# Dividing each sequence at tile 19 by the core's number, with a new preamble of loads

**Profiler page.** The page is one execution under the profiler, slowest core; times in us unless marked ns, Lnnn a source line. Parts: engine busy times, 40 slices in busy tenths (PEclk is TensorE's granted clock), DMA queues, the critical chain, the costliest instruction groups (busy, mean ns, idle before and its releaser), DMA issues.

```text
span 1485.2 us, 46847 instructions; the slowest of 8 cores (1468.2 to 1485.2 us)
## 1 busy us (share of the span) xinstructions
PE 1314.3 (88%) x18239; PEld 828.2 (56%) x18345; DVE 749.0 (50%) x1635; ACT 605.0 (41%) x1509; POOL 80.0 (5%) x125
## 2 busy tenths in 40 slices
PE   3178898899999999989999976888999999999998
PEld 1156566666676777767777754544444444444443
DVE  2325575776656667676676675684122222222222
ACT  0255444545566766757667541365110110110110
POOL 3011001210000000000000011002300000000000
PEclk9598898889899999999999985899999999999999
DMA  9996332320000000000000057369922003003002
GB/s 142 193 162 107 70 72 73 116 88 31 18 17 31 17 17 31 17 18 17 18 17 3 3 130 144 119 210 215 175 49 100 1 0 114 1 1 113 1 1 85
DMA packets 37073, 101.62 MB, mean 68 GB/s; under 512 B 6656, under 2 KB 9984, under 8 KB 35200
## 3 DMA queue, kind: packets, MB, share of 16 engines
q0 software_dynamic: 17168, 36.37, 15.5%
q1 hardware_dynamic: 19696, 62.25, 13.0%
HBM read 115.04 MB, written 19.92 MB: 91 GB/s over the span
## 4 chain that ended last, share of the span: by engine, by line
PE 78%; issue 7%; DVE 6%; DMA 4%; ACT 4%; SPq 1%; DVEq 0%; ACTq 0%
PE ps L944 21%; PE ps L712 11%; PE ps L954 10%; PE ps L729 5%; PE ps L914 4%; PE ps L800 3%; PE ps L816 3%; PE ps L814 3%; PE ps L769 2%; DMA arena<-sel 2%; PE ps L873 2%; ACT arena L994 1%; DVE arena L1283 1%; PE ps L852 1%; PE ps L839 1%
## 5 line engine op out<-in xcount | busy, mean ns | idle before, releaser
L944 PE MATMUL ps<-arena 128*128 128x512 bf16 x1380 | 305.1, 381 | 2.0 <-issue 0.5
L944 PEld LDWEIGHTS ps<-arena 128*128 128x128 bf16 x1408 | 138.2, 98 | 168.1 <-issue 3.5
L712 PE MATMUL ps<-arena 128*128 128x256 bf16 x1536 | 208.2, 288 | 17.4 <-ACT arena L994 11.4
L1108 ACT ACTIVATE arena<-ps 128x512 f32<-128x512 f32 x88 | 52.5, 597 | 361.6 <-PE ps L944 361.6
L1409 DVE TENSOR_TENSOR arena<-arena,ps 128x512 bf16<-128x512 f32 x88 | 60.5, 688 | 243.5 <-PE ps L944 243.5
L712 PEld LDWEIGHTS ps<-arena 128*128 128x128 bf16 x1536 | 149.4, 103 | 47.2 <-issue 19.8
L954 PE MATMUL ps<-arena 128*128 128x512 bf16 x690 | 151.9, 379 | 0.7
L1283 DVE TENSOR_TENSOR arena<-arena,ps 128x512 bf16<-128x512 bf16 x128 | 87.5, 684 | 65.3 <-PE ps L816 64.7
L954 PEld LDWEIGHTS ps<-arena 128*128 128x128 bf16 x704 | 68.8, 98 | 83.1
L816 PE MATMUL ps<-arena 64*64 64x32 bf16 x2560 | 101.2, 183 | 4.3 <-issue 1.9
L814 PE MATMUL ps<-arena 64*64 64x32 bf16 x2048 | 87.3, 183 | 15.3 <-DVE arena L1274 8.1
(11 more groups left out here) (181 smaller groups left out, 1848.3 us busy)
## 6 DMA issues: line engine op xcount, KB each, us to landing
arena<-xo SPq DMA_DIRECT2D x32, 512.0 KB, 4.2
arena<-w_ada POOLq DMA_DIRECT2D x12, 1024.0 KB, 17.0
arena<-xp SPq DMA_DIRECT2D x16, 512.0 KB, 5.2
x_rows<-arena SPq DMA_DIRECT2D x16, 512.0 KB, 4.7
arena<-x_rows SPq DMA_DIRECT2D x16, 512.0 KB, 3.4
y<-arena SPq DMA_DIRECT2D x16, 512.0 KB, 2.7
arena<-w_gate POOLq DMA_DIRECT2D x22, 256.0 KB, 12.6
arena<-w_up POOLq DMA_DIRECT2D x22, 256.0 KB, 12.7
```

What stands on the lines that cost most here:

```text
L712: ins = mm(pt[:, 0:256], win3[:, kc, c0:c0 + 128], hT3[n % 2][:, kc, :], kc == 0, kc == 7)
L944: ins = e.matmul(pt[:, :], lhsT=blocks[k][:, kc, :], rhs=h2T3[:, kc, t0:t0 + 512], start=kc == 0, stop=kc == 7)
```

**Timings so far.**

| | before |
| --- | --- |
| time, median of 3 runs (lowest, highest) | 1486.67 us (1481.35, 1570.74) |
| span of the profiled execution, slowest core | 1485.2 us |
| spans of cores 0 to 7 | 1485.2, 1468.2, 1473.0, 1481.1, 1471.9, 1477.9, 1473.4, 1479.5 us |
| granted TensorE clock, mean of the cores | 0.940 to 0.947 of full speed |
| PE (TensorE matmuls) busy | 1314.3 us, 88% |
| DVE (VectorE) busy | 749.0 us, 50% |
| ACT (ScalarE) busy | 605.0 us, 41% |
| chain that ended last | PE 78%, issue 7%, DVE 6%, DMA 4%, ACT 4% |
| FFN gate and up matmuls (L944) | 1380 recorded, 305.1 us busy |
| FFN down matmuls (L954) | 690 recorded, 151.9 us busy |
| projection matmuls (L712) | 1536, 208.2 us busy |

**Computes.**

```python
split_sizes = (GDN_WIDTH,) * 4 + (GDN_HEADS,) * 2 + (SWA_WIDTH, SWA_KV_WIDTH, SWA_KV_WIDTH)   # 512 x4, 8 x2, 512, 128, 128
...
    c_act = jax.nn.silu(c)
        mod = (c_act @ w_ada[l] + b_ada[l])[:, None, :]
        shift1, scale1, gate1, shift2, scale2, gate2 = jnp.split(mod, 6, axis=-1)
        h = rms_norm(x, norm1_w[l]) * (1.0 + scale1) + shift1
        proj = h @ w_in[l]
        gq, gk, gv, gz, ga, gb, sq, sk, sv = jnp.split(proj, split_points, axis=-1)
        qkv = jax.nn.silu(causal_depthwise_conv(jnp.concatenate([gq, gk, gv], axis=-1), conv_w[l]))
        gq, gk, gv = jnp.split(qkv, 3, axis=-1)
...
        o_g = gated_delta_rule_chunked(q_g, k_g, v_g, g, beta).astype(x.dtype)
        o_g = rms_norm(o_g, gdn_norm_w[l]) * jax.nn.silu(heads(gz))
...
        o_s = sliding_window_attention(q_s, k_s, v_s, sinks[l])
        mixed = jnp.concatenate([o_g, o_s], axis=-1) @ w_out[l]
        x = x + gate1 * mixed
        h2 = rms_norm(x, norm2_w[l]) * (1.0 + scale2) + shift2
        ffn = (jax.nn.silu(h2 @ w_gate[l]) * (h2 @ w_up[l])) @ w_down[l]
        x = x + gate2 * ffn
```

**Patch.** The sequence is divided at tile 19, in place of 16. An even core walks tiles 0 to 18, all full; an odd core walks tiles 0 to 18 light and 19 to 31 full. Both programs stand in one binary, and each engine branches on the lowest bit of the core's number at the start. The flag, the step that multiplied the state by it, and the step `pq` are gone. The FFN groups are 4, 4, 4, 4, 3 tiles on an even core and 4, 3, 3, 3 on an odd one. The 13 small constants are one DRAM tensor, loaded by one DMA ahead of x. An even core loads the q, k and v columns of w_in, then the rest of w_in, then the later w_ada chunks, each behind a tile's norm; an odd core loads the k and v columns, then one w_ada chunk and one part of the rest of w_in behind each tile's norm. The second norm's output stands tile by tile in the buffer of the mixing output, and w_ada's chunks and the folding of gate1 into w_out use other parts of it. PLACE_HEAD (even) holds the values of the old table's full columns; PLACE_TAIL (odd) the old values, with the light ones for the slots before tile 19's pair and up to FIRST_SLOTS_END = 1; OUT_HEAD has evenly spaced values from 17.80 to 21.32. SBUF's arena grows from 53200 to 55248 columns, and dynamic_dma_scratch_size is set to 8192.

```diff
-T_HALF = 2048
...
-NTILE = 32
-NPAIR = 16
+SEQ_TILES = 32
+HEAD_TILES = 19
+FIRST_SLOTS_END = 1
 
 RA = slice(0, 64)
 RB = slice(64, 128)
 PAR = (RA, RB)
 NFC = DFF // 128
 BS = [1, 2, 4, 8, 16, 32]
+CONSTS = (("cf", 448), ("sel", 32), ("b_cols", 32), ("convw", 48), ("qnw", 64), ("knw", 64), ("cfm", 8), ("n1w", 8), ("n2w", 8),
+          ("dtb", 8), ("sinks", 8), ("alog", 4), ("gnw", 1))
+N_CONST = sum(n for _, n in CONSTS)
...
+class Part:
+    def __init__(self, ns, nf, places, out_places, ada_at, wkv_loads, wrest_loads):
+        self.places, self.out_places = places, out_places
+        self.ns, self.nf, self.nt = ns, nf, ns + nf
+        self.np = (self.nt + 1) // 2
+        self.fp = ns // 2
+        self.ada_at = ada_at
+        self.wkv_loads, self.wrest_loads = wkv_loads, wrest_loads
+        groups = -(-nf // 4)
+        self.sizes = [nf // groups + (1 if g < nf % groups else 0) for g in range(groups)]
+        self.firsts = [sum(self.sizes[:g]) for g in range(groups)]
+    def column(self, n):
+        phases = (0, 1, 2) if self.ns else (0, 0, 1)
+        phase = phases[2] if n < FIRST_SLOTS_END else phases[1] if n >= 2 * self.fp - 3 else phases[0]
+        return 2 * phase + (0 if n % 2 else 1)
+    def width(self, p):
+        return 256 if 2 * p + 1 < self.nt else 128
+    def first_key_block(self, b):
+        return 1 if self.ns == 0 and b == 0 else 0
+HEAD = Part(0, HEAD_TILES, PLACE_HEAD, OUT_HEAD, {4: 0.30, 5: 0.60, 6: 1.30, 7: 1.60, 8: 2.30, 9: 2.60, 10: 3.30, 11: 3.60}, 8, 8)
+TAIL = Part(HEAD_TILES, SEQ_TILES - HEAD_TILES, PLACE_TAIL, OUT_TAIL, {4: 0.60, 5: 1.60, 6: 2.60, 7: 3.60, 8: 4.60, 9: 5.60, 10: 6.60, 11: 7.60}, 9, 24)
+def slot_steps(part, n):
     odd = n % 2 == 1
     out = []
+    column = part.column(n)
...
-        if t == 15:
-            add("flip")
...
+def mixing_steps(part):
     placed = []
-    for n in range(-5, NTILE + 2):
-        placed += slot_steps(n)
-    for kind, places in OUT_PLACE.items():
-        placed += [(at, 30, 0, (kind, t)) for t, at in enumerate(places)]
-    out = [p[3] for p in sorted(placed)]
+    for n in range(-5, part.nt + 2):
+        placed += slot_steps(part, n)
+    for kind, places in part.out_places.items():
+        placed += [(at, part.nt - 2, 0, (kind, t)) for t, at in enumerate(places)]
     for ci in range(4, 12):
-        at = out.index(("sm5", (ci - 4) // 2)) if ci % 2 == 0 else out.index(("pj", (ci - 4) // 2 + 1, 7))
-        out.insert(at + 1, ("ada", ci))
-    return out
+        placed.append((part.ada_at[ci], 0, 0, ("ada", ci)))
+    return [p[3] for p in sorted(placed)]
...
+class Order:
+    def __init__(self, part):
+        self.part = part
+        self.steps = mixing_steps(part)
+        self.plan = psum_plan(part, self.steps)
+        self.rank, seen = {}, {}
+        for s in self.steps:
+            self.rank[s] = seen.get(s[0], 0)
+            seen[s[0]] = self.rank[s] + 1
+        self.place_of = {s: i for i, s in enumerate(self.steps)}
+    def latest(self, st, n, subs):
+        return max(((st, n) + (c if isinstance(c, tuple) else (c,)) for c in subs), key=self.place_of.get)
+    def last_nT(self, p):
+        return max((("nT", t) for t in (2 * p, 2 * p + 1) if t < self.part.nt), key=self.rank.get)
...
-        wa = [oT[:, i * 4096:(i + 1) * 4096] for i in range(3)]
-        ba, modc, dtmp = [], None, None
-        tail = [oT[:, 12288 + i * 1024:12288 + (i + 1) * 1024].bitcast(F32) for i in range(4)]
+        tiles_of = lambda a, n: oT[:, a * 1024:(a + n) * 1024]
+        wa = [tiles_of(11, 4), tiles_of(15, 4), tiles_of(3, 4)]
+        wa_of = [2, 0, 1, 2, 0, 1, 0, 1, 0, 1, 0, 1]
+        wa_turn = [sum(1 for k in range(ci) if wa_of[k] == wa_of[ci]) for ci in range(12)]
+        wa_before = [max([k for k in range(ci) if wa_of[k] == wa_of[ci]], default=None) for ci in range(12)]
...
-        def sync_program(e):
-            e.dma_start(out=cfm[:], in_=cfm_d).then_inc(l_cfm, 16)
-            e.dma_start(out=cf[:], in_=cf_d).then_inc(l_cf, 16)
-            for dst, src in ((flag, flag_d), (n1w, n1w_d), (n2w, n2w_d), (gnw, gnw_d), (bcol, bcol_d)):
-                e.dma_start(out=dst[:], in_=src).then_inc(l_const, 16)
-            for dst, src in ((convw, convw_d), (negA, alog_d), (dtb, dtb_d), (qnw, qnw_d), (knw, knw_d), (esink, sinks_d)):
-                e.dma_start(out=dst[:], in_=src).then_inc(l_constA, 16)
-            e.dma_start(out=sel[0:96, :], in_=sel_d).then_inc(l_constA, 16)
+        def sync_program(e, o):
+            part, steps, plan, rank, latest, last_nT = o.part, o.steps, o.plan, o.rank, o.latest, o.last_nT
+            e.dma_start(out=consts[:], in_=const_d).then_inc(l_const, 16)
 
             def load_x(t):
                 if t >= 2:
                     e.wait_ge(s_xh, rank[("nx", t - 2)] + 1)
-                src = (xp if t < 16 else xo)[(t % 16) * 128:(t % 16 + 1) * 128, :]
-                e.dma_start(out=xt[t % 2][:], in_=src).then_inc(l_x[t % 2], 16)
+                e.dma_start(out=xt[t % 2][:], in_=x_d[t * 128:(t + 1) * 128, :]).then_inc(l_x[t % 2], 16)
...
-        def pool_program(e):
+            e.wait_ge(st_y, 16 * part.nf)
+        def pool_program(e, o):
+            part, steps, plan, rank, latest, last_nT = o.part, o.steps, o.plan, o.rank, o.latest, o.last_nT
             def load_wa(ci):
-                if ci >= 3:
-                    b, j = plan[("ada", ci - 3)]
+                if wa_before[ci] is not None:
+                    b, j = plan[("ada", wa_before[ci])]
                     e.wait_ge(full_[b], j + 1)
-                e.dma_start(out=wa[ci % 3][:, :], in_=wada_d[ci]).then_inc(l_wa[ci % 3], 16)
+                e.dma_start(out=wa[wa_of[ci]][:, :], in_=wada_d[ci]).then_inc(l_wa[wa_of[ci]], 16)
 
             e.dma_start(out=cb[:], in_=cb_d).then_inc(l_cb, 16)
             for ci in range(4):
                 load_wa(ci)
-            for kc in range(8):
-                e.dma_start(out=win3[:, kc, 512:1536], in_=win_v[:, kc, 512:1536]).then_inc(l_wkv, 16)
-            e.dma_start(out=win3[:, :, 2048:2080], in_=win_v[:, :, 2048:2080]).then_inc(l_wkv, 16)
-            for ci in range(4, 12):
-                load_wa(ci)
-                if ci == 4:
-                    e.dma_start(out=abias[:], in_=abias_d).then_inc(l_abias, 16)
-                kc = ci - 4
-                e.dma_start(out=win3[:, kc, 0:512], in_=win_v[:, kc, 0:512]).then_inc(l_wrest, 16)
-                e.dma_start(out=win3[:, kc, 1536:2048], in_=win_v[:, kc, 1536:2048]).then_inc(l_wrest, 16)
-                e.dma_start(out=win3[:, kc, 2080:2832], in_=win_v[:, kc, 2080:2832]).then_inc(l_wrest, 16)
+            def after_tile(t):
+                if t >= 0:
+                    e.wait_ge(s_xh, rank[("nx", t)] + 1)
+            if part.ns == 0:
+                for kc in range(8):
+                    e.dma_start(out=win3[:, kc, 0:1536], in_=win_v[:, kc, 0:1536]).then_inc(l_wkv, 16)
+                e.dma_start(out=abias[:], in_=abias_d).then_inc(l_abias, 16)
+                for kc in range(8):
+                    e.dma_start(out=win3[:, kc, 1536:2832], in_=win_v[:, kc, 1536:2832]).then_inc(l_wrest, 16)
+                for ci in range(4, 12):
+                    after_tile(2 + ci // 2)
+                    load_wa(ci)
+            else:
+                for kc in range(8):
+                    e.dma_start(out=win3[:, kc, 512:1536], in_=win_v[:, kc, 512:1536]).then_inc(l_wkv, 16)
+                e.dma_start(out=win3[:, :, 2048:2080], in_=win_v[:, :, 2048:2080]).then_inc(l_wkv, 16)
+                for ci in range(4, 12):
+                    after_tile(ci)
+                    load_wa(ci)
+                    if ci == 4:
+                        e.dma_start(out=abias[:], in_=abias_d).then_inc(l_abias, 16)
+                    kc = ci - 4
+                    e.dma_start(out=win3[:, kc, 0:512], in_=win_v[:, kc, 0:512]).then_inc(l_wrest, 16)
+                    e.dma_start(out=win3[:, kc, 1536:2048], in_=win_v[:, kc, 1536:2048]).then_inc(l_wrest, 16)
+                    e.dma_start(out=win3[:, kc, 2080:2832], in_=win_v[:, kc, 2080:2832]).then_inc(l_wrest, 16)
...
-                    if n >= 8 and not rest_waited:
-                        e.wait_ge(l_wrest, 16 * 24)
+                    if (st == "z" or (part.ns and n >= part.fp)) and not rest_waited:
+                        e.wait_ge(l_wrest, 16 * part.wrest_loads)
                         rest_waited = True
                     bank_read(last_nT(n))
+                    w = part.width(n)
                     for kc in range(8):
-                        ins = mm(pt[:, 0:256], win3[:, kc, c0:c0 + 128], hT3[n % 2][:, kc, :], kc == 0, kc == 7)
-                    ins.then_inc(filled, 1)
-                elif st == "pq":
-                    pt, _, filled = fill(s)
-                    e.wait_ge(l_wrest, 16 * 24)
-                    rest_waited = True
-                    bank_read(last_nT(n))
-                    for cc in range(4):
```

(185 more changed lines are left out.)

224 lines of the change are left out of this document (84 added, 140 removed), and 87 rows, old and new, of tables (OUT_HEAD, OUT_PLACE, OUT_TAIL, PLACE).

**After the run.** The kernel now needs 6.1% less time.

The changed kernel takes 1395.15 us (median of 4 runs, lowest 1391.93) beside 1485.75 us for the kernel before on the same chip: a ratio of 0.9391, 95% interval 0.9364 to 0.9419. That is 91 us less. The forecast was 1340 us, 146 less. One of the four runs took 1454.29 us with some cores at a lower granted clock (0.89 to 0.92); such slow runs are in the medians, and the ratios leave them out, so where a difference of medians and one of ratios disagree, the ratios are the better guide.

A forecast was written before the change was run, and what follows sets the result against it. TensorE was taken to bound everything. Odd cores: 1476 + 3 x 18.8 - 3 x (29.1 + 29 + 4.5) = 1345 us, some 15 less for the preamble, near 1330, the slowest some 9 later: 1340 us, range 1312 to 1368.

The forecast's parts named there:

- this FFN term: FFN on odd cores: 465/16 = 29 us a tile, saved for each of the three tiles moved to even cores.
- 4.5 us a tile: Output projection: estimated cost of its 16 matmuls and eight transposes for each tile.
- The preamble: Start of the kernel: loading the constants early was to save odd cores some 15 us.
- one early DMA: Start of odd cores: ends VectorE's 35 us wait for the last small constant, bringing some 15 us.
- The light tile: State-only tile: 18.8 us, from 16 level updates in the 75 us up to 400 us on core 0.
- the 44 of the forecast: Mixing and output on odd cores: 3 x (29.1 + 4.5) us saved, 3 x 18.8 us of light tiles added.
- Even cores: Whole span: 379 us of light tiles less, about 35 of them staying, and 188 us more: 1320 us.
- these loads: Start of even cores: all of w_in, needed before the first pair is done, gives back the some 15 us.
- 29.1: Level phase: us for each full tile, from 55 level updates in 400 us on core 0.
- the forecast's 35 us for the products and the overlap: Even cores: part of the 379 us of light tiles that stays, for conditioning products and overlapped full work.
- The way to slower: Even cores' full work beside loads: granted clock falls to 0.6, adding 370 us, 1690 us; chance of slower 0.01.
- -15, 0 and -131: Odd cores: some 15 us off for the preamble, no output-table term, and 1476 to 1345 us for the division.

**Why the prediction was wrong.**

The direction was right and the size was not: 1340 us was forecast and 1395 measured, 91 us gained in place of 146. Below, an odd core is one that walks 19 light tiles and 13 full ones, and an even core one that walks 19 full tiles. A level update is a VectorE sum inside the triangular inverse, four per tile; the level phase runs from the first to the last of them, and the handover from the last to the start of the FFN.

**The main cause of the gain is the division.** With everything else of the change kept and the division put back at tile 16, the kernel took 1507.4 us, and at tile 19 it takes 1395.2: 112 us. In the traces 85 us of them are the FFN of three tiles that moved to the even core (462 to 463 us for 16 tiles, 377 for 13). The prediction had this mechanism and this FFN term (3 x 29 us = 87).

**The main cause of the shortfall, measured with the division at 16, is the new spacing of the output steps, for which the prediction had no term.** It priced the output projection by its work, 4.5 us a tile, and took the new tables as equal in effect. They put each tile's scaling on VectorE behind the next tile's sums, and its transposes on TensorE right ahead of the next output projection but one. TensorE waited 21 us at those transposes on an even core and 13 us on an odd one. With the division at 16 the evenly spaced table took 1507.4 us and the old table on odd cores 1479.5, so the table cost 28 us there: 17 in the handover (82.6 us against 65.2, mean of the odd cores) and the rest in the level phase (850 against 838). In that experiment all four kinds of output steps moved together, and which of them costs how much is not shown. At tile 19, where only the transposes were moved one interval later, the kernel went from 1395.2 to 1383.6 us (10 us less by the ratios), and the handover from 75.4 to 67.5 us on odd cores. What a full return to the old spacing would give at 19 was not run, as that table has places for 16 tiles. An estimate: the old table's 65 us for 16 tiles make 53 us for 13, where the change took 75, so some 22 us on odd cores.

**The preamble was forecast at 15 us, and came to about 4.** With the division at 16 and the old output table, what was left of the change took 1479.5 us against 1483.5. The step "one early DMA brings the 15 us for which the first transposes had waited" failed: the wait did go, and the transposes came 10 us earlier, but the next thing the projection needed was w_in, which landed at 63.7 us. The projection started 5.5 us earlier and not 15. Nor is the start the whole of it: in the kernel divided at 16 with the old output table, the first level update comes at 105 to 107 us on odd cores, some 10 us earlier than the 112 to 120 of the kernel before, but the level phase is 5 us longer (838 us against 833, means of the cores). What takes these back, the later conditioning products or another part of the new order, was not separated. The branch may have a part in the late w_in: on an odd core GpSimd issued its first DMA at 10.0 us, where the kernel before did at 1.5. In the kernel with the later loads queued at once, that first DMA stood at 5.9 to 6.9 us and the projection started at 61.2 to 63.5 us, against 9.1 to 12.0 and 63.9 to 67.9 as changed; but that run changed the order of loads too, and no kernel with the new preamble is without the branch.

**The light tile was priced too low, 18.8 us.** The level updates of light tiles come in bunches, and a window of 75 us caught 16 of them. Over eight whole tiles of the kernel before, 210 to 387 us on core 0, a light tile takes 177/8 = 22.1 us, and after the change on core 1, 199 to 377 us, it takes 178/8 = 22.2. Each window below starts and ends with the first level update of a tile: tile 4, 12 and 16 before, then tile 4, 12, 16 and 19 after (span; VectorE busy (count, to which an update on the window's end can add one), clock, DMA share, GB/s):

```profile
210.00:387.00 177.00, 22.21 (x33) 0.87 0.21 68
387.00:493.00 106.00, 10.63 (x16) 0.97 0.07 23
```

```profile
199.00:377.00 178.00, 22.16 (x33) 0.92 0.34 90
377.00:468.00 91.00, 10.63 (x16) 0.83 0.11 32
468.00:565.00 97.00, 8.70 (x13) 1.00 0.09 24
```

That is 3 x 3.3 = 10 us. The last window holds the light tiles 16 to 18, and they take 97 us, 32 each: the slots in which they are inverted already carry the projection and attention of full tiles three ahead, and tile 18 shares its pair with tile 19. With the division at 16, where these three are full, the same stretch took 98 us on an odd core (475 to 573). What the light tiles save comes in the slots before, where tiles 12 to 15 took 91 us in place of 106. In all, three tiles less of mixing and output gave 112 - 85 = 27 us and not the 44 of the forecast: the level phase fell by 20 us (850 to 830, mean of the odd cores; the forecast had 31) and the handover by 7 (82.6 to 75.4; the forecast had 13.5).

**Even cores were forecast at 1320 us and took 1388.** Taken apart by the same stages, the forecast's sum has about 116 us up to the first level update, 576 of level phase, 78 of handover and 550 of FFN; core 0 measured 144, 599, 92 and 550. The FFN was right. Of the late start 20 us are waits for w_in (12.6 and 7.5 us, core 4); the prediction said that these loads would give back what the preamble brought, and they gave back more. The 19 tiles took 31.5 us each and not 29.1, of which the forecast's 35 us for the products and the overlap covered a part, and 21 us of the handover are waits behind the scaled rows.

**The way to slower did not come.** The mean granted clock of even cores is 0.95 to 0.97, above the odd cores' 0.93 to 0.94. It was 0.80 on core 0 from 42 to 144 us, while the loads came in, and 0.99 in the full work from 144 to 281 us. So dense full work beside the loads did not hold TensorE at 0.6.

**The account in three steps.** Before 1484, the preamble and the rest -4, the output table +28, the division -112: 1396 us, beside 1395 measured. Each step is the difference between two neighbours in one chain of kernels, so that this comes out is no test of the account; it shows where the forecast's terms missed, with -15, 0 and -131 for the same three. With the ratios of the runs in place of their medians the three are -4, +32 and -119.

**What to carry to other kernels.**

A table of places is part of the kernel's cost, even where the work stays the same: after re-spacing it, look at who stands ahead of whom on each in-order engine, above all where a short dependent step (a scale, a norm) is queued behind a long foreign one. Price a stage in a software pipeline over a whole number of its periods, since a window that cuts through bunches misprices the unit, and expect that moving a boundary by three tiles in a pipeline eight tiles deep changes the slots ahead of the boundary and not those at it (here 15 us in the four tiles before, 1 us in the three at it). And when a wait at the start is removed, ask what lands next: a part of the gain can end there.

**What the runs showed that was not expected.**

The two sides of the branch at the start begin at different times. In the kernel before, ScalarE's first instruction stood at 1.05 us and GpSimd's first DMA at 1.54 us. After the change they stand at 2.71 and 3.26 us on an even core (the If side), and at 5.02 and 10.00 us on an odd one (the Else side). Over the odd cores GpSimd's first DMA lies between 9.1 and 12.0 us. The first w_ada matmul runs at 15.1 to 16.7 us on even cores and at 23.4 to 28.9 us on odd ones, and in each of the four other kernels with the branch the odd cores are late in the same way (23.5 to 30.3 us against 14.9 to 18.0); in the kernel before it ran at 13.9 to 15.5 us on all of them. What takes this time, the jump itself or something else at the start, no row shows.
